# Constant products for TensorE in six waits of a two-block hybrid kernel

## The edit

`keep_clock` is called at six places in the code of TensorE: at the beginning of the merge (30 products), in hgrn behind the first gate tiles (80), in dsa behind the swap of the halves (40) and behind the first gate tiles (60), in fox behind the transposes of the values (20), and in mla behind the sums of squares (40). That is 600 products more, each of 128 columns by 256, float16. They wait for nothing and nothing waits for them, but TensorE works them off in order.

```diff
@@ merge_stage, tensor
     def tensor(pe):
+        keep_clock(pe, mem, 7, 30)
         for i in range(BR):
@@ hgrn_stage, tensor
             gates.tensor(pe, sig, 0)
+            keep_clock(pe, mem, 7, 80)
             for n in range(len(ALL) + 1):
                 if n < len(ALL):
                     need("factors", n + 1)
@@ dsa_stage, tensor
             mm.then_inc(sig("halves_swapped"), 1)
+            keep_clock(pe, mem, 6, 40)
             need("roped", 1)
@@ dsa_stage, tensor
             gates.tensor(pe, sig, 0)
+            keep_clock(pe, mem, 6, 60)
             need("values", 2)
             need("key_bias", NBLK)
             att.tensor(pe, sig)
@@ fox_stage, tensor
             mm.then_inc(sig("values_turned"), 1)
+            keep_clock(pe, mem, 7, 20)
             pe.wait_ge(sig("values"), 1)
             pe.wait_ge(sig("forget_sums"), 1)
@@ mla_stage, tensor
             mm.then_inc(sig("square_sums"), 1)
+            keep_clock(pe, mem, 7, 40)
             need("latents", 3)
```

## What the kernel has to compute

```python
def first_block(x, ...):                       # layers of the first model
    for layer in range(DEPTH):
        p = rms_norm(h, norm_mix_g[layer]) @ w_in[layer]
        p_a, p_b, p_c, p_gate = _split(p, (A_COLS, B_COLS, C_COLS, GATE_COLS))
        y_a = rwkv7_branch(p_a, ...)
        y_b = hgrn2_branch(p_b, lower_bounds[layer], b_gn_g[layer])      # "hgrn"
        y_c = dsa_branch(p_c, cos, sin)                                  # "dsa"
        branch = jnp.einsum('bsnc,ncd->bsnd', jnp.stack([y_a, y_b, y_c], axis=2), w_branch[layer])
        gates = jax.nn.sigmoid(p_gate.reshape(bsz, seq, N_BRANCH, D_MODEL))
        h = h + jnp.sum(gates * branch, axis=2) @ w_o[layer]             # "merge"
        h = h + conv_glu(rms_norm(h, norm_ffn_g[layer]), ...)
    return rms_norm(h, norm_final_g)

def second_block(x, ...):                      # layers of the second model
    for l in range(DEPTH):
        x = x + 0.5 * swiglu(rmsnorm(x, ffn1_norm[l]), ...)
        x = x + hybrid_mixer(rmsnorm(x, mix_norm[l]), ...)   # delta rule, "fox", "mla", then a merge
        x = x + 0.5 * swiglu(rmsnorm(x, ffn2_norm[l]), ...)
    return rmsnorm(x, final_norm)
```

## The kernel as it stood

| | |
|---|---|
| time, median of 3 runs | 3018.05 us (3008.35 to 3019.95) |
| the profiled execution's own time | 3014.28 us, span 3010.5 us |
| TensorE busy | 2722.9 us (90%), 25404 products |
| VectorE busy | 1861.9 us (62%) |
| ScalarE busy | 1363.3 us (45%) |
| mean granted TensorE clock | 0.936 of full |
| DMA | 386.49 MB, mean 128 GB/s |

### One profiled run, no edit

How to read it: one execution, slowest core, us unless ns; L and a number is a source line. 1 busy time by engine, 2 the same in 40 slices (tenths; PEclk the granted TensorE clock), 3 DMA queues, 4 the chain that set the end, 5 groups by cost and what they waited for, 6 DMA issues and landing times. The chain is left out here.

```text
span 3010.5 us, 58436 instructions
## 1 busy us (share of the span) xinstructions
PE 2722.9 (90%) x25404; PEld 2326.3 (77%) x25404; DVE 1861.9 (62%) x2628; ACT 1363.3 (45%) x1925; POOL 83.7 (3%) x120
## 2 busy tenths in 40 slices
PE   7987779999896689999998898899999988978999
PEld 6776658888785568888887775688888877757888
DVE  5655767966746767946565534676565655346764
ACT  5523245656414256645454232554454542325543
POOL 0010000000110000000001100000000011000000
PEclk9997889999987899999998888999999988889999
DMA  5311115564211134555542120355555421103553
GB/s 222 106 58 56 70 58 180 197 218 156 100 43 57 58 116 177 197 186 182 197 148 87 48 80 28 116 179 198 212 189 204 142 80 58 71 30 125 179 200 126
DMA packets 54687, 386.49 MB, mean 128 GB/s; under 512 B 6688, under 2 KB 7328, under 8 KB 8352
## 3 DMA queue, kind: packets, MB, share of 16 engines
q1 hardware_dynamic: 54432, 382.76, 35.6%
HBM read 381.69 MB, written 1.05 MB: 127 GB/s over the span
## 5 line engine op out<-in xcount | busy, mean ns | idle before, releaser
L321 PE MATMUL banks<-normed_high,weights_high 128*128 128x256 f16 (+1 forms) x4096 | 1143.5, 279 | 42.8 <-DVE weights_low L307 20.3
L322 PE MATMUL banks<-normed_low,weights_high 128*128 128x256 f16 (+1 forms) x4096 | 1142.3, 279 | 0.0
L323 PE MATMUL banks<-normed_high,weights_low 128*128 128x256 f16 (+1 forms) x4096 | 1140.6, 278 | 0.0
L307 DVE SCALAR_TENSOR_TENSOR weights_low<-weight_ring,weights_high 128x2048 f16<-128x2048 f32 x336 | 765.4, 2279 | 370.2 <-ACT weights_high L301 356.0
L301 ACT ACTIVATE weights_high<-weight_ring 128x2048 f16<-128x2048 f32 x306 | 580.7, 1898 | 222.8 <-PE banks L323 210.7
L321 PEld LDWEIGHTS banks<-normed_high,weights_high 128*128 128x128 f16 (+1 forms) x4096 | 410.0, 100 | 121.6 <-issue 29.9
L321 PE MATMUL banks<-projected,weights_high 128*128 128x256 f16 x1696 | 466.2, 275 | 29.3 <-DVE projected L332 29.3
L322 PE MATMUL banks<-projected,weights_high 128*128 128x256 f16 x1696 | 466.4, 275 | 0.0
L323 PE MATMUL banks<-projected,weights_low 128*128 128x256 f16 x1696 | 466.0, 275 | 0.0
L323 PEld LDWEIGHTS banks<-normed_high,weights_low 128*128 128x128 f16 (+1 forms) x4096 | 409.3, 100 | 56.7
L322 PEld LDWEIGHTS banks<-normed_low,weights_high 128*128 128x128 f16 (+1 forms) x4096 | 409.0, 100 | 56.0 <-issue 1.3
(11 more groups left out here) (399 smaller groups left out, 3008.2 us busy)
## 6 DMA issues: line engine op xcount, KB each, us to landing
weight_ring<-w SPq DMA_DIRECT2D x356, 1024.0 KB, 4.8
small_weights<-small SPq DMA_DIRECT2D x2, 1280.0 KB, 7.2
constants<-const SPq DMA_DIRECT2D x1, 1601.0 KB, 10.1
weight_ring<-w SPq DMA_DIRECT2D x2, 640.0 KB, 3.8
residual<-xt SPq DMA_DIRECT2D x1, 1024.0 KB, 4.8
small_weights<-small SPq DMA_DIRECT2D x2, 512.0 KB, 10.8
out<-residual SPq DMA_DIRECT2D x4, 256.0 KB, 2.5
parameters<-par SPq DMA_DIRECT2D x2, 115.5 KB, 9.7
```

Source lines behind the costliest of these rows:

```text
L307: nc.vector.scalar_tensor_tensor(out=self.part(self.mem.w_low, g), in0=self.part(self.mem.ring, g), scalar=W_SCALE, in1=self.part(self.mem ...
L321: pe.matmul(out, w_high, high, start=start, stop=False, skip_group_check=skip)
L322: pe.matmul(out, w_high, low, start=False, stop=False, skip_group_check=skip)
L323: return pe.matmul(out, w_low, high, start=False, stop=stop, skip_group_check=skip)
```

## A guess before measuring

The prediction took TensorE to bound the kernel nearly everywhere (busy 90%). Its terms of 11, 8, 4, 6 and 0 us summed to 29 us, cut by a quarter to 22 us: 2996 us, range 2980 to 3011 us.

## Measured

Change in run time: -0.43%.

The changed kernel takes 3002.04 us (median of 9 runs, 2997.63 to 3008.80) against 3014.75 us (9 runs, 3008.35 to 3021.43) for the kernel before in the same sessions. The ratio is 0.9957, with a 95% interval from 0.9945 to 0.9969: faster, by 12.7 us or 0.43%. The forecast was 22 us, from 3018.05 to 2996 us.

A forecast was written before the change was run, and what follows sets the result against it.

The forecast's parts named there:

- The bound and the place: Whole kernel: TensorE-bound (busy 90%); in waits the clock halves after about 4 us, work behind runs at half another 4 to 6.
- The clock should be up when its work starts: Behind the filled waits: the products mostly fit, and the real work then begins with the clock up; merge's wait 7.3 us.
- the merges: Work behind the merge's wait: 5.5 us at half, 2.7 us back, four times, 11 us.
- fox: Work behind fox's wait: 2 us back of the 5.3 us at half, twice, 4 us.
- mla: Work behind mla's wait: 6.2 us at half, 3 us back, twice, 6 us.
- dsa: Transposes and dot products ahead of VectorE's selection, 2 us back; attention, 2 us of 7.7 at half; twice, 8 us.
- hgrn: Behind hgrn's wait of 13.3 us: nothing gained, as 80 products end some 4.7 us early, so the clock falls.
- The other reason: hgrn, behind the wait: VectorE sets the pace there anyhow, so nothing is gained.
- The sum: All treated stages together: 29 us back, before the discount.
- The discount of a quarter: Whole sum: a quarter counted as lost to VectorE, ScalarE and the ends of stages, leaving 22 us.
- the outcome that got 0.26: Whole kernel: time within 0.5% of the kernel before, chance 0.26; faster by over 0.5% got 0.70, slower 0.04.
- The rival: In the waits: products at half throughout overshoot by 1 to 2 us each, about 3030 us; no separate chance given.

## Afterwards

### Why the kernel became faster, and by little more than half of what was forecast

**The main cause.** The kernel gained 12.7 us where 22 us were forecast. Time comes back only where TensorE's real work, on the path to the end, moves from half to the full clock, and then at most half of it. The added products cut the time at half by 115 us (385 to 270 us), but 81 us of that lay in waits, where the clock costs nothing. On busy TensorE it fell by 34 us, and the span by 11.1 us. At most places the products put off the fall of the clock and did not prevent it: they ended 2 to 5.6 us before the wait did, and part or all of the work behind them ran at half all the same. With the products of hgrn and dsa in place, the clock inside three of their waits rose from 0.50 or 0.52 to 0.87, 0.97 and 1.00, the clock on the work behind from 0.53, 0.54 and 0.52 only to 0.53, 0.54 and 0.59, and the stages lasted the same to 0.03 us, in a kernel without the merges' products whose earlier stages run as in the kernel before. With hgrn's 80 products raised to 130, which reach to the wait's end, the clock was 1.00 up to the wait's end and over the work behind, and hgrn took 80.6 us instead of 83.7. With these 130 products all four runs (2990.85 to 2998.89 us) were faster than all five of a kernel with 80 beside it (3000.65 to 3005.10 us), by 5.4 us in the medians, and the two hgrn stages were 6.2 us shorter.

The Trainium skill's page "TensorE: Matmul & The Clock Gate", section "Terms", prices throttled time at its length times (1 - K/N), a half here. Taken over the whole 115 us that would be 57 us, and over the 34 us on busy TensorE 17 us; the trace gives 11.1 us. Time at half in a wait thus costs nothing; that what is still too much lay off the path to the end is not shown. Between runs of one kernel the traces agree with the rule in part: without the merges' products two runs at mean clocks of 0.948 and 0.943, about 30 us at half apart, differed by 15.8 us, but of two runs of the changed kernel the one at 0.955 took 3001.26 us and the one at 0.951 only 2997.63 us.

**The bound and the place** (TensorE waits, the clock falls about 4 us into a wait, the work behind pays) was right in the main: before the change 5.5 us of the first merge's work ran at half. The 4 us hold for the first hgrn, for dsa and for the second merge (3.9 to 4.5 us). In the second hgrn and the other merges the clock fell 2.6 to 3.5 us into the wait, in fox 0.6 and 1.1 us, and in mla it was at half before the wait began.

**"The clock should be up when its work starts"** is the step that failed, first of all for the merges: forecast 11 us, traced 3.3 us. Two errors are in it. The 5.5 us at half were read from the first merge and put down four times; in the four merges it was 5.5, 3.6, 5.5 and 3.0 us, so that half of it is 8.8 us and not 11. The times say the same: the four merges reached their first residual write 49.3, 48.4, 49.3 and 48.0 us behind the meeting of the engines, and the first one 46.6 us where the clock was up throughout, which leaves 8.5 us to win if the others could reach it too; the last two never came below 47.6 us in any trace. And the clock was not up: in the first two merges the 30 products ran at full speed, ended 2 us early, and 3.4 us of the real work still ran at half (48.3 us). In the last two the low stretch fell on the products, which then took 5.1 us instead of 3.4, but the work started at the full clock and then waited 1.2 us for VectorE's low halves (47.6 us). In three other traces with the same 30 products the first two merges took 46.6 us, 6.6 us won in all. What decides on which side of the wait's end the low stretch falls was not found, but it goes with the stage ahead: in the five traces with 30 products dsa took 81.3 to 81.4 us ahead of each first residual at 48.3 us, and 82.5 to 82.8 us ahead of each at 46.6 us, so that the two together take 129.1 to 129.7 us either way (131.9 and 129.8 before).

**fox**, forecast 4 us from 5.3 us at half (its row gives 5.5), gave 2.6 us, and **mla**, forecast 6 us, gave 2.4 us. Both kept 3.4 us at half behind the wait, of 5.5 and 6.2 us before; in mla (6.2 - 3.4) / 2 = 1.4 us is just what the first stage lost in length. With 60 instead of 40 products in mla that stretch only moved 10 us on and nothing more was won, in the one kernel; in a kernel with the counts raised at all six places it vanished and mla took 86.5 us.

**dsa**, forecast 8 us, gave nothing: the changed kernel's dsa stages are 1.4 us shorter in sum, but the first took 81.4 us also in a kernel without any product in it, and between two kernels on one chip, one with the products of hgrn and dsa and one without, these stages differed by no more than 0.02 us. The step that failed is that the transposes and dot products at half hold up VectorE's selection by 2 us. With the clock up there, the selection's last instruction began 0.4 us earlier, 37.1 us behind the stage's start instead of 37.5: VectorE waited only 1.4 us for TensorE there, and its own work sets the rest. The attention's stretch behind the second wait went from 0.52 to 0.65 only, and its 2 us did not come; with 100 products instead of 60, which ended 1.5 us before the wait did, the attention still had 6.9 us at half.

**hgrn**, forecast nothing, gave nothing, for the reason named (the products end early enough for the clock to fall). The other reason, that VectorE sets the pace there, was wrong: with the wait filled to its end, the stage is 3.1 us shorter. The 4.7 us at half behind the wait can account for 2.4 us of it; later low stretches of the stage became shorter too.

**The sum** was thus 29 us where the stages gave 8.3 us (11.6 with the two merges' other case), against 12.7 us measured (9.3 to 16.6). The discount of a quarter, for which no row was named, covered part of the surplus, so that the measured time lies well inside the range given. Part of the nearness is luck: the kernel before measured 3014.75 us over nine runs and not the 3018.05 us from which the forecast was counted. The time of 3002.04 us is 6 us above the forecast, but the gain is 9 us short of it; it lies under the 3003 us that stood for faster by over 0.5%, and is 0.43%, which is the outcome that got 0.26. The rival, products at half that overshoot their waits, took place in a few merges with 48 products (7.1 us in a wait of 5.5, first residual at 48.0 us) and in none of the changed kernel's merges, where at most 3.4 us of the 30 products ran at half and they took 5.1 us. All 30 at half, 6.4 us, would not have fitted: of the merge's wait of 7.3 us 1.8 us lie ahead of the meeting, where they cannot run.

**What stays open.** In the pair of traces the first projection, to which nothing was added, is 3.1 us shorter, at a mean clock of 1.00 instead of 0.98; seven other traces have it at 136.7 to 137.1 us, so this is chance. The merges' products alone took 7.6 us off the time (ratio 0.9973, 0.9963 to 0.9983), and the others without the merges' took nothing that can be measured (0.9999, 0.9986 to 1.0013), although fox and mla were 5.1 us shorter in that kernel's trace, more than its interval allows (4.2 us). By the times the merges' products carry the gain, by the stages fox and mla carry more than half of what the added products gave, and this is not resolved. The two together fall 4.7 us short of the change's 12.7, within what the intervals allow. Low stretches that come and go from trace to trace in stages that nobody touched are larger than that: the first rwkv stage took 133.3, 140.4 or 142.0 us, the second 131.6 to 138.7 us. In mla 60 products gained nothing in the one kernel and 3.3 us a stage in the other, which was not explained either. With the counts raised at all six places both fox stages took 7 to 10 us longer, with 20 us at half late in their attention; 36 products in fox without the other raised counts did not bring that, and the cause was not found.

### What to carry to other kernels

Price a low clock by the busy time of the engine at half on the critical path, stage by stage and copy by copy, not by the mean clock or by one stretch times the number of copies. Fill a wait to its end: with a gap of about 2 us the merges, fox and mla gave part of their gain, and with one of 5 us hgrn gave none. Do not fill beyond it, as 48 products took 7.1 us in 5.5 us where a low stretch fell on them. Even a filled wait does not settle where the low stretch goes, so after the change look at the clock of the stretch behind the wait. Where another engine sets the pace behind the wait, as VectorE's selection did, a full clock buys next to nothing (0.4 us here). Stage lengths read from the meetings of the engines show effects of 1 us that the runs' spread of 10 us hides, but stages that nobody touched moved by up to 9 us between traces, so only what returns in several traces counts.

### What the runs showed of the hardware that was not expected

A stretch at half clock is not tied to a wait. In the kernel before, the delta stage has 10 us at half in which TensorE is busy all the time, and it was busy all the time, at the full clock, in the 9.7 us ahead of them. The clock falls in the middle of a run of small float32 products (8 x 128 and 128 x 128, lines 2860 and 2862).

```profile
1687.00:1696.70 9.70, 9.70 (x83) 8.12 (x81) 1.12 (x2) 2.57 (x3) 0.00 (x0) 1.00 0.00 0
1696.80:1706.90 10.10, 10.10 (x36) 6.94 (x36) 1.83 (x6) 4.22 (x9) 0.00 (x0) 0.50 0.00 0
```

The same stage begins with 17 us at half. That stretch does follow a wait, of 3.0 us at the meeting, but it goes on through 17 us of busy TensorE, where the work behind the waits that the change fills had the full clock back after 3 to 8 us. The rows are the last 17 us ahead of the stage, with the wait at their end, and its first 17 us.

```profile
1615.00:1631.90 16.90, 14.00 (x156) 12.41 (x154) 5.04 (x5) 4.63 (x7) 0.00 (x0) 1.00 0.00 1
1632.00:1649.00 17.00, 17.00 (x57) 11.72 (x58) 5.47 (x10) 4.16 (x9) 3.83 (x5) 0.50 0.11 40
```

The two delta stages spend 44 us each of their 141.5 us at half, 88 us in all, about as much as the work behind all the waits that the change fills (some 80 us). And the stages come in a few fixed lengths: the first hgrn and dsa took 83.65 and 82.65 us, or 84.5 and 81.4 us, whichever products were in them or not (as long as hgrn's wait was not filled to its end). The Trainium skill's page "TensorE: Matmul & The Clock Gate", section "What's actually happening", says of a kernel's beginning that the number of matmuls at the low clock varies from run to run of one kernel. The traces agree for a stage further on: the first rwkv stage, which is the same in all the kernels, took 133.3 us at a mean clock of 0.92 or 142.0 us at 0.86.
